# Hybrid attention and gated linear attention block: the store of the bias lines is issued from ScalarE's DMA queue

## The chip, the cores and the metric

The kernel runs on the 8 cores of one Trainium2 chip. Each core has TensorE (PE; its weight loads are shown as PEld), VectorE (DVE), ScalarE (ACT), GpSimd (POOL) and SyncE (SP), and 16 DMA engines that all queues of the core share. The metric is the device time of the slowest core in microseconds (us). Before the change it is 277.35 us, the median of 3 runs (276.94 to 279.07).

## The reference

One decoder block on x (2048 tokens, width 1024, float32). After an RMSNorm, one projection gives the queries, keys, values and gates of two head groups:

```
attn = sliding_window_attention(q_a, k_a, v_a, sinks, rel_bias) * silu(z_a)
gk   = log_sigmoid(r_g @ w_gate_up + b_gate) / 16
o    = gla_chunked(q_g, k_g, v_g, gk)          # state <- decay * state + k_to_end^T v, chunks of 64
gla  = rmsnorm(o, gla_norm_gain) * silu(z_g)
out  = rmsnorm(x + concat([attn, gla]) @ w_out, final_norm_gain)
```

The attention looks back over a window of 128 tokens. Its scores get a bias that depends on the head and on the distance alone: `rel_bias[t5_causal_bucket(dist)]`, with -1e30 outside the window. For one head, row i of the 128x256 bias tile is therefore one line of 384 numbers, shifted by i.

## The kernel before

**Tiles.** Each core owns two tiles of 128 tokens. It also runs over the 14 tiles that lie ahead of them, newest first, to get the state with which its gated linear attention starts. The 16 tiles are taken in 8 pairs, q = 0 to 7 (the loops `for q in range(PAIRS)` on each engine). Every tile is loaded twice by SyncE's DMA queue, transposed (`xt_raw`, 512 KB, L442) and as it is (`x_raw`, 512 KB, L455). In the program a load of `x_raw` for pair q+2 stands in turn q, and waits until VectorE has finished with the tile whose buffer it takes.

**The work of a pair.** TensorE projects keys and the low-rank gate (L1465), forms the gates (L1475, L1484), sums them (`sfx`, L1493 to L1503) and adds the product of the weighted keys with x to four banks (`m_bank`, L1519). ScalarE takes the squares of x (L711), copies and splits tiles (L698, L732), computes the exponentials (`e_w`, L771, and L739 to L747) and splits the weights (`w_slot` from `w_raw`, L414). VectorE makes the low halves of all splits (L424, L1022, L1042). GpSimd does the small norm steps (L573 to L581) and running sums.

**Weights.** `load_w` (L464) loads 512 KB pieces into two buffers of `w_raw`. A piece waits until VectorE has split the piece that had its buffer. `LOADS` says which pieces are issued in which turn, `PIECES` in which turn ScalarE splits them: one piece in turn 5, two in turns 6 and 7.

**The bias lines.** GpSimd builds `line` (8 heads x 384 numbers, one head in a partition) between its other steps (L614). One DMA (L510) stores each line 128 times to `bias_lines` in DRAM, 1,536 KB. After the 8 turns, eight DMAs (`load_bias`, L518) read it back with a stride that shifts row i by i numbers; GpSimd adds the penalty of the first core's missing keys (L661), and the scores take it from there. SyncE waits for the store with `line_stored` ahead of the first `load_bias`.

**Order.** Each engine's program is written out by hand, and each engine runs its own strictly in order. SyncE's program issues the loads and, at the end of turn 4, the store. A wait in it holds all DMAs behind it.

Of the kernel before, what the change touches and what calls it, by code (L numbers as in the profile page):

```python
# [27 lines left out]
P = 128  # L28
# [10 lines left out]
AH, AKV, AD = 8, 2, 64  # L39
# [42 lines left out]
def bucket_runs():  # L82

    runs = []
    for j in range(P, 2 * P):
        b = bucket(2 * P - 1 - j)
        if runs and runs[-1][2] == b:
            runs[-1][1] = j + 1
        else:
            runs.append([j, j + 1, b])  # L90
    return runs
# [16 lines left out]
def hybrid_block(nc, xt, x, halo, w_kr, w_groups, norm_gain, w_gate_up, b_gate, rel_bias, sinks, gla_norm_gain,  # L108
                 final_norm_gain, out):
    line_dram = nc.dram_tensor("bias_lines", (AH, P, 3 * P), F32)  # L110
    runs = bucket_runs()

    with ExitStack() as ctx:
# [6 lines left out]
        def sem(name):  # L120
            return ctx.enter_context(nc.semaphore(name))
# [47 lines left out]
        with ExitStack() as scope:  # L169
            def s1(name, shape, dt=F32):  # L170
                return sb(name, shape, dt, scope)
# [27 lines left out]
            line = s1("line", [AH, 3 * P])  # L199
# [60 lines left out]
        line_set = sem("line_set")  # L260
        line_stored = sem("line_stored")
# [146 lines left out]
        def split_hi(act, g, kts):  # L408

            if 0 in kts:  # L410
                w_free(act, g)
            for kt in kts:
                wait_w_loaded(act, g, kt)
                nc.scalar.activation(w_home(g)[:, 0, kt, :], w_raw_at(g, kt), ACT.Copy,  # L414
                                     scale=w_gain(g, kt)).then_inc(w_hi, 1)
# [20 lines left out]
        with nc.Block() as block:  # L436
            @block.sync
            def _(sp):
                def load_xt(i):
                    if i >= 3:  # L440
                        sp.wait_ge(xt_lo, i - 2)
                    sp.dma_start(xt_raw[:, i % 3], xt[i // 2, :, i % 2]).then_inc(xt_loaded[i % 3], 16)  # L442
# [5 lines left out]
                def load_x(i):  # L448
                    if i in (2, 3):
                        sp.wait_ge(w_lo, split_count(G_KR, 2 * i + 1))  # L450
                    if i >= 4:
                        sp.wait_ge(ss_ready, i - 3)
                    if i >= 6:
                        sp.wait_ge(x_lo, i - 5)
                    sp.dma_start(x_raw[:, i % 4], x[i // 2, :, i % 2]).then_inc(x_loaded[i % 4], 16)  # L455

                def load_w(g, kt):
                    n = w_piece(g, kt)
                    if g == G_KR:
                        dst = w_raw[:, n, :, 0:KR] if n < 2 else x_raw[:, n, 0:2 * KR].rearrange("p (k c) -> p k c", k=2)  # L460
                        sp.dma_start(dst, w_kr[:, kt:kt + 2, :]).then_inc(w_loaded[n] if n < 2 else wkr_loaded[n - 2], 16)
                        return
                    sp.wait_ge(w_lo, 2 * n - 2 if n >= 6 else split_count(G_KR, 2 * (n - 4) + 1))
                    sp.dma_start(w_raw[:, n % 2], w_groups[g - 1, :, kt:kt + 2, :]).then_inc(w_loaded[n % 2], 16)  # L464
# [27 lines left out]
                for q in range(PAIRS):  # L492
                    if 2 * q + 6 < STEPS:
                        load_xt(2 * q + 6)
                    if q == 0:
                        load_x(4)
                        load_x(5)
                    if q == 0:
                        load_xt(7)
                    for g, kt in LOADS[q]:  # L500
                        load_w(g, kt)
                    if q >= 1 and 2 * q + 7 < STEPS:
                        load_xt(2 * q + 7)
                    if q >= 1 and 2 * q + 4 < STEPS:
                        load_x(2 * q + 4)
                        load_x(2 * q + 5)
                    if q == 4:

                        sp.wait_ge(line_set, 2 + len(runs))
                        sp.dma_start(line_dram.ap(), line[:].unsqueeze(1).to_broadcast((AH, P, 3 * P)))\  # L510
                          .then_inc(line_stored, 16)
                for kt in range(0, KT, 2):
                    load_w(G_Q, kt)
                sp.wait_ge(line_stored, 16)
# [175 lines left out]
            def _(act):  # L690
                nc.scalar.preload_act_table_set("natural_log_exp_and_others")

                def xt_part_hi(i):

                    act.wait_ge(xt_loaded[i % 3], 16 * (i // 3 + 1))
                    if i >= 5:
                        act.wait_ge(kr_filled, i - 1)
                    nc.scalar.activation(xt_split(i)[:, 0], xt_raw[:, i % 3], ACT.Copy).then_inc(xt_hi, 1)  # L698
# [8 lines left out]
                def square_x(i):  # L707
                    act.wait_ge(x_loaded[i % 4], 16 * (i // 4 + 1))
                    if i >= 1:
                        act.wait_ge(ss_ready, i)  # L710
                    nc.scalar.activation(junk[:], x_raw[:, i % 4, :], ACT.Square,  # L711
                                         accum_out=ss[:, i:i + 1]).then_inc(ss_ready, 1)
# [14 lines left out]
                def x_part_hi(i):  # L727

                    act.wait_ge(x_loaded[i % 4], 16 * (i // 4 + 1))
                    if i >= 4:  # L730
                        act.wait_ge(m_filled, i - 3)
                    nc.scalar.activation(x_s[:, i % 2, 0, :], x_raw[:, i % 4, :], ACT.Copy).then_inc(x_hi[1], 1)  # L732
# [32 lines left out]
                def key_decays(q):  # L765

                    act.wait_ge(sfx_filled, q)
                    if q >= 2:
                        act.wait_ge(kw_ready, 2 * q - 2)
                    for s in range(2):  # L770
                        nc.scalar.activation(e_w[:, s], sfx[:, s * GKW:(s + 1) * GKW], ACT.Exp,  # L771
                                             scale=1.0 / GATE_NORM).then_inc(e_ready, 1)

                for q in range(PAIRS):
                    if q >= 2:
                        key_decays(q - 1)
                    if q == 2:
                        x_part_hi(3)
                    for g, kt in PIECES[q]:
                        split_hi(act, g, range(kt, kt + 2))  # L780
                    if 2 < q < PAIRS - 1:
                        square_x(2 * q + 2)
                    if q >= 2 and 2 * q + 4 < STEPS:
                        xt_part_hi(2 * q + 4)
                    act.wait_ge(rt_filled, q + 1)
                    if q >= 1:
                        act.wait_ge(gate_filled, q)
                    nc.scalar.activation(r_t[:], g_bank[:, 0:2 * P], ACT.Copy).then_inc(rt_hi, 1)
                    if q == PAIRS - 1:

                        act.wait_ge(fsum_ready, 2)
                        nc.scalar.activation(fexp[:], fsum[:], ACT.Exp, scale=1.0 / GATE_NORM).then_inc(fexp_ready, 1)
                        act.wait_ge(b_mid, 1)
                        nc.scalar.activation(e_up[:].rearrange("p j t i -> p (j t i)"),
                                             b_own[:].rearrange("p j t c i -> p (j t c i)"), ACT.Exp,
                                             scale=1.0 / GATE_NORM)
                        nc.scalar.activation(e_dn[:].rearrange("p j t i -> p (j t i)"),
                                             b_own[:].rearrange("p j t c i -> p (j t c i)"), ACT.Exp,
                                             scale=-1.0 / GATE_NORM).then_inc(decay_ready, 1)
                    if q == 1:  # L800
                        keys_out(3)
                    if q <= 2:
                        square_x(2 * q + 2)
                    elif q + 1 < PAIRS:
                        keys_out(2 * q + 2)
                    log_gate(q)
                    if q == 0:
                        xt_part_hi(6)
                        keys_out(2)
                        continue  # L810
                    if q + 1 < PAIRS:
                        square_x(2 * q + 3)
                    if q == 1:
                        keys_out(4)
                        keys_out(5)
                        continue
                    if 2 * q + 5 < STEPS:
                        xt_part_hi(2 * q + 5)
                    x_part_hi(2 * q + 1)
                    if q + 1 < PAIRS:  # L820
                        keys_out(2 * q + 3)
# [1050 lines left out]
```

## Time and profile before

| What | Value |
|---|---|
| device time, median of 3 runs | 277.35 us (276.94 to 279.07) |
| profiled execution: span from first to last instruction, slowest core (core 1) | 275.1 us |
| spans of the 8 cores | 269.4 to 275.1 us |
| PE busy | 227.7 us (83%) |
| DVE busy | 170.8 us (62%) |
| ACT busy | 148.5 us (54%) |
| POOL busy | 79.3 us (29%) |
| DMA queue of SyncE (q1) | 38.41 MB, 51.0% of 16 engines |

The profiled execution shows its span only; the runs count what lies around it too, and the three stand 1.8 to 4.0 us above that span. The page's second part cuts the span into 40 slices of 6.88 us and gives a digit for each: the busy tenths of an engine, of the granted TensorE clock (PEclk, 9 is full) and of the DMA engines. Slices 15 to 20 cover 96 to 138 us, the stretch that the rows below look at.

### The profile page before, as it was taken

What the parts mean: (1) busy time and instruction counts of PE and PEld (TensorE: products, weight loads), DVE (VectorE), ACT (ScalarE), POOL (GpSimd) and SP (SyncE); (2) the same over time, 40 slices, a digit from 0 to 9 for tenths busy, and PEclk for the clock granted to TensorE, in tenths of its full rate; (3) what the DMA queues carried; (4) which work ended last, traced back from release to release, by engine and by line L of the source; (5) the groups of instructions that cost most, each with busy time, mean ns of one, the idle gap of its engine ahead of it and who ended that gap; (6) DMA issues with size and microseconds to landing.
All of it is one profiled execution on the core that took longest, in us unless ns stands there. A gap on an engine that the chain in (4) does not pass through costs nothing.

```text
span 275.1 us, 4959 instructions; the slowest of 8 cores (269.4 to 275.1 us)
## 1 busy us (share of the span) xinstructions
PE 227.7 (83%) x1424; PEld 201.1 (73%) x1424; DVE 170.8 (62%) x290; ACT 148.5 (54%) x297; POOL 79.3 (29%) x140
## 2 busy tenths in 40 slices
PE   4695967898989999800399999989999999999990
PEld 4684966797978899800398899867998676788890
DVE  0642557869696989600478785454999766576423
ACT  3644754677483858100556445166694987467221
POOL 3012256949476535200152000030000124231101
PEclk9899799999999999975579999999999999999996
DMA  5989687474747445664500424755364250558011
GB/s 89 286 207 239 217 251 263 107 274 102 210 156 226 152 113 88 118 96 71 204 4 5 150 39 139 177 179 157 89 163 135 76 152 4 150 119 262 6 76 76
DMA packets 15823, 38.71 MB, mean 141 GB/s; under 512 B 3203, under 2 KB 7094, under 8 KB 15670
## 3 DMA queue, kind: packets, MB, share of 16 engines
q1 hardware_dynamic: 15798, 38.41, 51.0%
q8 instruction: 12, 0.20, 0.3%
q14 instruction: 13, 0.11, 0.1%
HBM read 35.78 MB, written 2.62 MB: 140 GB/s over the span
## 4 chain that ended last, share of the span: by engine, by line
PE 52%; DMA 20%; POOL 8%; SPq 6%; issue 5%; DVE 4%; ACT 3%; POOLq 0%; DVEq 0%; ACTq 0%
PE acc L1541 26%; DMA w_raw<-w_groups 11%; PE m_bank L1519 8%; DMA xt_raw<-xt 8%; POOL line L614 3%; PE m_bank L1585 2%; PE m_bank L1568 2%; SPq L455 2%; PE m_bank L1655 1%; PE sfx L1674 1%; PE m_bank L1635 1%; PE m_bank L1634 1%; POOL tot L600 1%; PE sfx L1703 1%; PE acc L1703 1%
## 5 line engine op out<-in xcount | busy, mean ns | idle before, releaser
L1541 PE MATMUL acc<-w_slot,xt_own 128*128 128x512 f32 x240 | 59.1, 397 | 1.2 <-ACT vb L939 1.2
L1541 PEld LDWEIGHTS acc<-w_slot,xt_own 128*128 128x128 f32 x240 | 44.0, 189 | 11.4 <-issue 2.5
L1519 PE MATMUL m_bank<-kw_s,x_s 128*128 128x256 f32 x336 | 46.1, 294 | 3.3 <-DVE kw_s L1113 3.2
L1519 PEld LDWEIGHTS m_bank<-kw_s,x_s 128*128 128x128 f32 x336 | 43.6, 201 | 4.8 <-issue 4.7
L414 ACT ACTIVATE w_slot<-w_raw,gain_col 128x512 fp32r<-128x512 f32 x40 | 26.4, 719 | 37.6 <-DMA w_raw<-w_groups 37.6
L424 DVE SCALAR_TENSOR_TENSOR w_slot<-w_raw,gain_col,w_slot 128x512 fp32r<-128x512 f32 x40 | 28.0, 745 | 30.1 <-ACT w_slot L414 30.0
L1465 PE MATMUL acc<-wkr,xt_s 128*128 128x272 f32 x240 | 33.2, 291 | 3.6 <-DVE xt_s L1022 2.8
L1465 PEld LDWEIGHTS acc<-wkr,xt_s 128*128 128x128 f32 x240 | 31.0, 188 | 4.8 <-issue 4.7
L573 POOL TENSOR_SCALAR ms<-ss 128x1 f32<-128x1 f32 x16 | 3.9, 243 | 74.4 <-ACT junk L711 74.1
L1484 PE MATMUL g_bank<-up_s,r_t 128*128 128x256 f32 x14 | 3.4, 327 | 21.3 <-DVE r_t L1153 21.3
L1022 DVE TENSOR_TENSOR xt_s<-xt_raw,xt_s 128x1024 fp32r<-128x1024 f32 x13 | 16.6, 1281 | 5.9 <-ACT xt_s L698 5.6
L1042 DVE TENSOR_TENSOR x_s<-x_raw,x_s 128x1024 fp32r<-128x1024 f32 x14 | 19.4, 1386 | 0.5
L711 ACT ACTIVATE junk<-x_raw 128x1024 bf16<-128x1024 f32 x16 | 16.8, 1050 | 3.6 <-DMA x_raw<-x 3.6
L1484 PEld LDWEIGHTS g_bank<-up_s,r_t 128*128 128x128 f32 x14 | 2.3, 206 | 22.0 <-issue 22.0
L1541 PE MATMUL acc<-w_slot,mix_t 128*128 128x512 f32 x72 | 17.1, 395 | 0.0
L614 POOL TENSOR_SCALAR line<-zline,rel_t 8x1 f32<-8x1 f32 (+11 forms) x32 | 16.4, 541 | 0.0
L1541 PEld LDWEIGHTS acc<-w_slot,mix_t 128*128 128x128 f32 x72 | 13.5, 188 | 3.1
L698 ACT ACTIVATE xt_s<-xt_raw 128x1024 fp32r<-128x1024 f32 x11 | 11.6, 1051 | 6.1 <-DMA xt_raw<-xt 6.1
L1465 PE MATMUL m_bank<-wkr,xt_s 128*128 128x272 f32 x72 | 11.3, 317 | 1.7 <-DVE xt_s L1022 1.7
L639 POOL TENSOR_TENSOR gate_s<-z_s,rden 128x512 f32<-128x512 f32 x2 | 2.4, 1197 | 35.7 <-ACT z_s L881 35.7
L576 POOL TENSOR_TENSOR rstd<-ms,neg_half 128x1 f32<-128x1 f32 x16 | 11.4, 713 | 2.7 <-POOL ms L573 0.5
L1465 PEld LDWEIGHTS m_bank<-wkr,xt_s 128*128 128x128 f32 x72 | 10.6, 214 | 1.9 <-issue 1.9
(204 smaller groups left out, 404.5 us busy)
## 6 DMA issues: line engine op xcount, KB each, us to landing
w_raw<-w_groups SPq DMA_DIRECT2D x28, 512.0 KB, 4.7
x_raw<-x SPq DMA_DIRECT2D x16, 512.0 KB, 7.1
xt_raw<-xt SPq DMA_DIRECT2D x14, 512.0 KB, 7.8
bias_lines<-line SPq DMA_DIRECT2D x1, 1536.0 KB
xt_raw<-xt SPq DMA_DIRECT2D x4, 256.0 KB, 6.6
bias<-bias_lines SPq DMA_DIRECT2D x8, 128.0 KB, 3.2
y<-x SPq DMA_DIRECT2D x1, 1024.0 KB, 8.6
out<-probs_t SPq DMA_DIRECT2D x2, 320.0 KB, 2.2
```

Of the source, the lines that this page charges most:

```text
L414: nc.scalar.activation(w_home(g)[:, 0, kt, :], w_raw_at(g, kt), ACT.Copy, scale=w_gain(g, kt)).then_inc(w_hi, 1)
L424: nc.vector.scalar_tensor_tensor(out=w_home(g)[:, 1, kt, :], in0=w_raw_at(g, kt), scalar=w_gain(g, kt), in1=w_home(g)[:, 0, kt, :].bitcast ...
L576: nc.gpsimd.tensor_tensor(rstd[:, cols], ms[:, cols], neg_half[:, 0:1], ALU.pow)\
L614: nc.gpsimd.tensor_scalar(line[:, a:b], zline[:, 0:b - a], rel_t[:, k:k + 1], None, ALU.add).then_inc(line_set, 1)
L698: nc.scalar.activation(xt_split(i)[:, 0], xt_raw[:, i % 3], ACT.Copy).then_inc(xt_hi, 1)
L711: nc.scalar.activation(junk[:], x_raw[:, i % 4, :], ACT.Square, accum_out=ss[:, i:i + 1]).then_inc(ss_ready, 1)
L1022: nc.vector.tensor_tensor(xt_split(i)[:, 1], xt_raw[:, i % 3], xt_split(i)[:, 0].bitcast(F32), ALU.subtract).then_inc(xt_lo, 1)
L1042: nc.vector.tensor_tensor(x_s[:, i % 2, 1, :], x_raw[:, i % 4, :], x_s[:, i % 2, 0, :].bitcast(F32), ALU.subtract).then_inc(x_lo, 1)
L1465: last = nc.tensor.matmul(dst, src[:, a, kt, :], wkr[:, w, kt, :], start=(kt == 0 and n == 0), stop=(kt == KT - 1 and n == 2))
L1484: last = nc.tensor.matmul(g_bank[:, n * 2 * P:(n + 1) * 2 * P], a, b, start=True, stop=True)
L1519: last = nc.tensor.matmul(m_bank[kt // 2][:, kt % 2 * GKW:kt % 2 * GKW + GKW], x_s[:, s, a, kt * P:(kt + 1) * P], kw_s[:, w, s, :], start= ...
L1541: last = nc.tensor.matmul(acc[b][:, :], src, w_home(g)[:, w, kt, :], start=(kt == 0 and n == 0), stop=(kt == KT - 1 and n == 2))
```

## The change

The store leaves SyncE's program, where it stood at the end of turn 4, and stands in ScalarE's program at the top of turn 5, ahead of `key_decays(4)`. It is the same DMA with the same wait for `line` and the same completion semaphore; SyncE still waits for that semaphore ahead of the loads of the bias.

```
@@ SyncE's program, at the end of a turn q
                         load_x(2 * q + 5)
-                    if q == 4:
-
-                        sp.wait_ge(line_set, 2 + len(runs))
-                        sp.dma_start(line_dram.ap(), line[:].unsqueeze(1).to_broadcast((AH, P, 3 * P)))\
-                          .then_inc(line_stored, 16)
                 for kt in range(0, KT, 2):
                     load_w(G_Q, kt)
                 sp.wait_ge(line_stored, 16)
@@ ScalarE's program
                 for q in range(PAIRS):
+                    if q == 5:
+
+                        act.wait_ge(line_set, 2 + len(runs))
+                        nc.scalar.dma_start(line_dram.ap(), line[:].unsqueeze(1).to_broadcast((AH, P, 3 * P)))\
+                            .then_inc(line_stored, 16)
                     if q >= 2:
                         key_decays(q - 1)
```

On SyncE, before, the store stood between two loads of x and the next piece of weights (from the end of turn 4 into turn 5):

```order
L455 DMA x_raw<-x 128x1024 x2
L510 DMA bias_lines<-line 1024x1x384
L464 DMA w_raw<-w_groups 128x1024
L455 DMA x_raw<-x 128x1024 x2
L464 DMA w_raw<-w_groups 128x1024 x6
```

Now the same place reads:

```order
L455 DMA x_raw<-x 128x1024 x2
L464 DMA w_raw<-w_groups 128x1024
L455 DMA x_raw<-x 128x1024 x2
L464 DMA w_raw<-w_groups 128x1024 x6
```

Nothing else moved on SyncE. On ScalarE, from the end of turn 4 into turn 5, before (`kx` are the keys of a prefix tile, `e_w` their decay, `w_slot` the split weights, `junk,ss` the squares of x):

```order
L732 ACTIVATE x_s<-x_raw 128x1024
L725 ACTIVATE kx<-acc,rr 128x256
L771 ACTIVATE e_w<-sfx 128x256 x2
L414 ACTIVATE w_slot<-w_raw,gain_col 128x512 x2
L711 ACTIVATE junk,ss<-x_raw 128x1024
```

Now (the lines of ScalarE's functions are 5 lower, behind the five that SyncE lost):

```order
L727 ACTIVATE x_s<-x_raw 128x1024
L720 ACTIVATE kx<-acc,rr 128x256
L773 DMA bias_lines<-line 1024x1x384
L766 ACTIVATE e_w<-sfx 128x256 x2
L414 ACTIVATE w_slot<-w_raw,gain_col 128x512 x2
L706 ACTIVATE junk,ss<-x_raw 128x1024
```

The store stands between the last keys of turn 4 and the exponentials of the suffix sums. The order on TensorE, VectorE and GpSimd is the same.

## Rows read from the trace of the kernel before

**Rows 1.** The page's head, and TensorE's busy tenths in the 40 slices.

```profile
span 275.1 us, 4959 instructions; the slowest of 8 cores (269.4 to 275.1 us)
...
PE   4695967898989999800399999989999999999990
```

**Rows 2.** Chain that ended last, 88 to 152 us: start, us, what.

```profile
100.35 31.55 DMA w_raw<-w_groups
```

**Rows 3.** Waits, 90 to 140 us: total, times, longest (us).

```profile
ACT w_slot L414 <- DMA w_raw<-w_groups: 20.8, 1, 20.8
...
PE g_bank L1484 <- DVE r_t L1153: 19.0, 1, 19.0
```

**Rows 4.** The same wait of TensorE on core 5.

```profile
PE g_bank L1484 <- DVE r_t L1153: 20.6, 1, 20.6
```

**Rows 5.** Timeline of SyncE's queue in narrow windows: start, us, line, operation, tiles.

```profile
96.53 0.33 SPq L455 DMA_DIRECT2D x_raw<-x  x1
...
96.96 0.80 SPq L510 DMA_DIRECT2D bias_lines<-line  x1
...
100.35 6.55 SPq L464 DMA_DIRECT2D w_raw<-w_groups  x1
...
107.06 3.72 SPq L455 DMA_DIRECT2D x_raw<-x  x1
```

**Rows 6.** DMA, 98 to 131 us: queues, then issues with KB and us to landing.

```profile
DMA packets 1508, 3.33 MB, mean 101 GB/s; under 512 B 58, under 2 KB 1082, under 8 KB 1507
...
q8 instruction: 1, 0.02, 0.2%
...
w_raw<-w_groups SPq DMA_DIRECT2D x2, 512.0 KB, 26.2
x_raw<-x SPq DMA_DIRECT2D x2, 512.0 KB, 24.8
```

**Rows 7.** The same of 60 to 90 us.

```profile
x_raw<-x SPq DMA_DIRECT2D x3, 512.0 KB, 4.6
w_raw<-w_groups SPq DMA_DIRECT2D x3, 512.0 KB, 5.5
```

**Rows 8.** Stretches: length, busy us PE, PEld, DVE, ACT, POOL; clock, DMA share, GB/s.

```profile
83.00:90.00 7.00, 6.53 (x54) 6.41 (x54) 4.67 (x9) 2.45 (x6) 4.05 (x10) 1.00 0.63 207
...
122.00:130.00 8.00, 0.00 (x0) 0.00 (x0) 0.00 (x0) 0.00 (x0) 0.00 (x0) 0.50 0.46 55
```

**Rows 9.** Timeline of TensorE, 90 to 175 us: start, us, line, tiles; idle before it.

```profile
102.02 0.41 PE L1484 MATMUL g_bank<-up_s,r_t 128*128 128x256 f32 x2
102.27 3.04 PE L1519 MATMUL m_bank<-kw_s,x_s 128*128 128x256 f32 x24
...
135.41 0.77 PE L1484 MATMUL g_bank<-up_s,r_t 128*128 128x256 f32 x2 [18.98 <-DVE r_t L1153]
135.97 5.29 PE L1519 MATMUL m_bank<-kw_s,x_s 128*128 128x256 f32 x24
```

**Rows 10.** Timeline of ScalarE, 90 to 140 us.

```profile
93.66 0.48 ACT L725 ACTIVATE kx<-acc,rr 128x256 f32<-128x256 f32 x1 [0.23 <-DVE r_s L1052]
94.77 0.66 ACT L771 ACTIVATE e_w<-sfx 128x256 f32<-128x256 f32 x2 [0.64 <-PE sfx L1503]
...
104.63 1.04 ACT L711 ACTIVATE junk<-x_raw 128x1024 bf16<-128x1024 f32 x1
...
131.98 1.33 ACT L414 ACTIVATE w_slot<-w_raw,gain_col 128x512 fp32r<-128x512 f32 x2 [20.84 <-DMA w_raw<-w_groups]
```

**Rows 11.** Timeline of VectorE, 90 to 140 us.

```profile
103.95 1.22 DVE L1042 TENSOR_TENSOR x_s<-x_raw,x_s 128x1024 fp32r<-128x1024 f32 x1
...
113.12 1.40 DVE L424 SCALAR_TENSOR_TENSOR w_slot<-w_raw,gain_col,w_slot 128x512 fp32r<-128x512 f32 x2
```

**Rows 12.** Timeline of GpSimd, 75 to 210 us: the last lines.

```profile
82.26 3.85 POOL L614 TENSOR_SCALAR line<-zline,rel_t 8x1 f32<-8x1 f32 x8
```

**Rows 13.** Timeline of SyncE's queue, 60 to 200 us: the loads of the bias.

```profile
170.28 4.55 SPq L518 DMA_DIRECT2D bias<-bias_lines  x8
```

## The prediction

> **What bounds the kernel now.** I read the page's slices first. TensorE is busy 8 or 9 tenths nearly everywhere from slice 7 on, except for a hole: slices 18 and 19 show 0 and slice 20 shows 3 [rows 1]. So TensorE sets the pace, and the hole is the one large thing beside it. The chain of waits says what fills it: one DMA of weights, issued at 100.35 us, is on the chain for 31.55 us [rows 2]. The waits give its cost at each engine: ScalarE waits 20.8 us for that piece of weights, and TensorE 19.0 us for what comes out of it through `r_t` [rows 3]. The hole is on all cores; core 5 shows 20.6 us [rows 4].
>
> Is 31.55 us the length of that transfer? No. In a stretch with no store, 512 KB of weights land in 5.5 us and of x in 4.6 us [rows 7]. In the stretch of the hole, pieces of the same size take 26.2 and 24.8 us [rows 6]. SyncE's queue shows what stands ahead of them: the store, issued at 96.96 us for 0.80 us. The next issue, of weights, takes 6.55 us and the one after it 3.72 us, where an ordinary one takes 0.33 us [rows 5]: the queue is so full that it takes nothing in. While all engines rest, the DMA engines move 55 GB/s at a share of 0.46, so 0.46 * 16 = 7.4 of them are at work. Between 83 and 90 us it is 207 GB/s at 0.63 [rows 8]. 1,082 packets under 2 KB fit the store's 1,024 rows of 1,536 B [rows 6]. At 55 GB/s its 1.573 MB take 28.6 us. Issued at 97, it ends at some 126 to 130 us, just before ScalarE goes on at 131.98 [rows 10].
>
> So the reading is: the store runs slowly on half of the DMA engines, and each load issued behind it waits for it on that half. The store itself isn't urgent. Its reader, the loads of the bias, stands at 170.28 us [rows 13].
>
> **The change part by part.**
>
> (1) *The store is no longer ahead of the loads in SyncE's queue.* Of SyncE's program one issue of 0.80 us goes; SyncE isn't what ends a wait there, so this is worth nothing by itself. What counts is the order of the packets. With the store in a queue of its own, can the loads pass its waiting rows? The trace before has only one data queue, so I bound it. The one end: not at all, and the stall stays. The other end: row by row, and TensorE's 18.98 us [rows 9] go. I take the other end. The nearest row is the packet of instructions, from another queue (q8), that passed within the store's stretch at 0.2% of 16 engines over 33 us, 1.06 us for 16 KB [rows 6]. It wasn't held for 25 us as the loads were, though its row doesn't say on which DMA engine it ran.
>
> The Trainium skill ("DMA: Bandwidth & Descriptors", section on queues, rings and completion order) states that SyncE and ScalarE each own one row of queues, and that each DMA engine goes round between the rows it has work for, a packet at a time. No row of this trace shows it; by that rule the full gain stands. The same page speaks against the change in another section ("Issuing engines are not separate DMA queues"): which engine issues saves only issue time. By that sentence alone the sum would be 0.80 us off the path, thus nothing; it is the last rival below.
>
> (2) *What is late next, once the hole is gone.* The store still shares 8 DMA engines with the loads. One row of it costs 28.6 us / 128 = 0.22 us, and a load has 128 rows over 16 engines, 8 each. One row of the store between every two rows of a load adds 8 * 0.22 = 1.8 us. So a load takes 4.6 + 1.8 = 6.4 us for x and 7.3 us for weights. Against the dates:
> - x of tile 13, issued at 96.53 [rows 5], lands at 103; its square stands at 104.63 [rows 10].
> - The weights issued at 100.35 land at 107.7; ScalarE wants them at 131.98 - 20.84 = 111.14 [rows 10].
> - x of tile 14 waits for VectorE at 103.95 + 1.22 = 105.17 [rows 11], lands at 111.6; its square follows the two split pieces, at 111.14 + 1.33 = 112.5.
> - The weights of turn 7 are issued when VectorE has split the pieces before, at 113.12 + 1.40 = 114.5 [rows 11] and at about 116. They share the DMA engines and land by some 122 and 124. A turn lasts 116.4 - 102.02 = 14.4 us (from L1484 [rows 9] to the place where TensorE stopped, 135.41 - 18.98), so the second is wanted at 111.14 + 14.4 = 125.5 and the first 1.3 us earlier.
>
> All are in time, the closest by about 1 us. I take 0 here, and keep the late case as a rival. TensorE would go on at about 116.4, where it stopped: 135.41 - 18.98. VectorE has two more halves of weights in a row there (1.4 us) ahead of the low part of `r_t`; I count 0.2 us for them.
>
> (3) *TensorE's clock.* In the hole the granted clock falls to 0.50 [rows 8], the 1.2 GHz level, after TensorE has done nothing, and the first work behind it is slow: 24 matmuls take 5.29 us where 24 of the same line took 3.04 at full clock, and two of L1484 take 0.77 instead of 0.41 [rows 9]. Without the hole the clock has no reason to fall: (5.29 - 3.04) + (0.77 - 0.41) = 2.6 us less.
>
> (4) *ScalarE issues the store.* GpSimd has finished the line at 82.26 + 3.85 = 86.1 [rows 12], so the added wait finds it done. ScalarE is free at 93.66 + 0.48 = 94.14, and its next step starts at 94.77, for it waits 0.64 us for TensorE [rows 10]. An issue of 0.80 us with a little ahead of it ends at 95.05: `e_w` is 0.3 us late, and on through `kx` and `kw_s` TensorE too. Bounds: 0 if the issue is an ordinary 0.33 us, and 6.55 - 0.64 = 5.9 us if ScalarE is held at the issue as SyncE was held with a full queue [rows 5]. I take 0.3, since ScalarE's queue is empty and the very same issue took 0.80.
>
> (5) *The bias.* All of it moves 21 us forward, so its loads are due at 170.28 - 21 = 149. The store starts at 94.5, needs 28.6 us and gives way to six loads of 8 rows at about 0.2 us each (207 GB/s over 10 busy engines is 20.5 GB/s, 4 KB in 0.2 us), 9.6 us. It ends at 133, 16 us ahead. Cost 0, covered by that much.
>
> **Sum:** -19.0 + 0.2 - 2.6 + 0.3 = -21.1 us. Against the profiled execution, 275.1 - 21.1 = 254.0 us of span on the same core. The median of the runs stands 2.25 us above that span, and I leave this as it is: 277.35 - 21.1 = 256.3 us. Core 1 has nearly the shortest hole; if another core were the slowest in a run, the hole would be up to 20.6, so 254.6 us.
>
> **Rivals.**
>
> *Loads pass, but not row by row* (0.19, with the held issue of part 4). If the DMA engines share by bytes, 4096 / 1536 = 2.7 rows of the store stand between two of a load, and it takes 4.8 us more instead of 1.8. Tile 14 is then 2 us late and the weights of turn 7 are 3 or 4 us late. For: dates as close as 1 us. Against: each late load slips only once. Time 258 to 262; the held issue gives 256.3 + 5.6 = 261.9.
>
> *Served in order of arrival, slower than before* (0.05). If a DMA engine finishes what reached it first, whatever the queue, the loads still wait for the store, which is now issued at 94.2 instead of 96.96. Then x of tile 13 (96.53) is caught behind it too, which was ahead of it before. ScalarE stops at 104.63 instead of 111.14, and goes on when the store has ended and that x has landed. The store ends 2.8 us earlier than before, and it no longer has that tile's rows ahead of it: about 127.5. The place reached at 131.98 before is reached at 127.5 + (111.14 - 104.63) = 134.0: 2.0 us slower, 279.4 us. It decides where x of tile 13 takes more than 8 us. Against it is the packet of q8.
>
> *The bias is late* (0.02). If the loads hold the store back so much that it takes over 55 us, the scores wait. 10 us over would give 266.
>
> *Nothing gained* (0.04). Who issues doesn't matter, and the loads and the store hinder each other as before: 276.5 to 277.5 us.
>
> **Numbers.** My forecast has 0.70, with its own range from 254.3 to 258. The predicted time is 256.3 us. With most of the late loads the range is 254.3 to 262.0 and leaves out under 2 in 10. A measurement tells about 1% (2.8 us) from no change. Faster by over 1%: 0.70 + 0.19 + 0.02 = 0.91. Within 1%: 0.04 and most of the 0.05, 0.07. Slower: 0.02, if the caught tile costs more than I worked out.
>
> **What would show it.** Part 1: no wait of over 2 us for `w_raw` or `x_raw` at ScalarE between 95 and 130, SyncE's issues there at 0.33 us, and loads landing in 6 to 8 us; slices 18 to 20 at 8 or 9. Part 3: a granted clock of 1.00 all through. Part 4: an issue of about 0.8 us in ScalarE's queue at 94. Part 5: the loads of the bias follow the last product at about 149, with SyncE not waiting for the store. I am wrong if x of tile 13 takes over 8 us, or if the hole opens again between 112 and 126 in front of `w_raw` or x of tile 14.

## The result: 267.26 us, 3.2% faster, half of what was forecast

The changed kernel takes 267.26 us (median of 3 runs, 267.03 to 269.97) where the kernel before takes 277.35. The ratio is 0.968, with a 95% interval from 0.962 to 0.974. That is 10.1 us less; the forecast was 21.1 us less, 256.3 us, with a range that ended at 262.0. In some executions the cores of one die run at a lower granted clock and take some per cent longer; such runs are left out of every ratio, and e7 and e10 below have too few others to give one.

The page of the changed kernel shows the answer to [rows 1]. Its slowest core is now core 7:

```profile
span 265.5 us, 4959 instructions; the slowest of 8 cores (258.9 to 265.5 us)
...
PE   4497776898989989609979999999999999999990
...
PEclk9989799799999999966999999999999999999996
...
q1 hardware_dynamic: 14766, 36.83, 47.6%
q10 hardware_dynamic: 1032, 1.57, 4.9%
```

A hole is still there, in slice 17 (6) and slice 18 (0), half as long as before (9.1 us instead of 19.0), and the clock still falls in it. The new queue q10 is ScalarE's: 1.57 MB in 1,032 packets, the store and nothing else (1,024 rows, and one short packet for each of 8 DMA engines).

The chain of waits (start, us, what) says what fills the hole now, as [rows 2] did before:

```profile
97.24 17.23 DMA x_raw<-x
...
120.65 10.54 DMA x_raw<-x
```

The first is the load of x of tile 13. The waits between 85 and 150 us (total, times, longest) show its cost, as [rows 3] did:

```profile
ACT junk L706 <- DMA x_raw<-x: 9.9, 2, 9.2
...
PE acc L1465 <- DVE xt_s L1022: 9.1, 1, 9.1
```

ScalarE waits 9.2 us for the x of tile 13, where it waited 20.8 for weights, and TensorE 9.1 instead of 19.0. The timeline of ScalarE has the moment, and the issue of the store:

```profile
94.36 0.47 ACT L720 ACTIVATE kx<-acc,rr 128x256 f32<-128x256 f32 x1 [0.23 <-DVE r_s L1052]
94.44 1.13 ACTq L773 DMA_DIRECT2D bias_lines<-line  x1
...
114.60 1.06 ACT L706 ACTIVATE junk<-x_raw 128x1024 bf16<-128x1024 f32 x1 [9.18 <-DMA x_raw<-x]
```

SyncE's queue is no longer held. Its issues in narrow windows, to be set beside [rows 5]:

```profile
97.24 0.33 SPq L455 DMA_DIRECT2D x_raw<-x  x1
...
101.06 0.47 SPq L464 DMA_DIRECT2D w_raw<-w_groups  x1
...
105.96 0.33 SPq L455 DMA_DIRECT2D x_raw<-x  x1
```

The loads themselves are late all the same. These are the DMA rows (KB, us to landing) of one load each: the x issued at 91.7, ahead of the store, the x issued at 97.2, the weights at 101.1 and the x at 106.0:

```profile
x_raw<-x SPq DMA_DIRECT2D x1, 512.0 KB, 4.8
...
x_raw<-x SPq DMA_DIRECT2D x1, 512.0 KB, 17.2
...
w_raw<-w_groups SPq DMA_DIRECT2D x1, 512.0 KB, 15.9
...
x_raw<-x SPq DMA_DIRECT2D x1, 512.0 KB, 13.3
```

So the store in its own queue holds each load for some 9 to 13 us instead of until its own end. The load of tile 13 was ahead of the store in the old order; now it is the first one behind it, and it has the tightest date of all.

**Where the time went.** The starts of `e_w` in ScalarE's timeline mark the turns. Core 1 of each kernel; the last columns are turns 5, 6 and 7:

| kernel | turn 5 | turn 6 | turn 7 |
|---|---|---|---|
| before | 14.5 us | 36.1 us | 13.6 us |
| changed | 22.4 us | 17.0 us | 14.6 us |
| store in 8 spread pieces (e2, below) | 14.5 us | 14.6 us | 14.6 us |

Against the clean row, the changed kernel loses 7.9 us in turn 5, the wait for tile 13, and 2.4 us in turn 6. The windows (length, busy us of PE, PEld, DVE, ACT, POOL, granted clock, DMA share, GB/s) explain the second:

```profile
98.00:109.00 11.00, 10.53 (x85) 10.25 (x84) 8.34 (x15) 4.20 (x8) 1.58 (x4) 1.00 0.69 122
110.50:118.50 8.00, 0.00 (x0) 0.00 (x0) 1.19 (x2) 3.76 (x7) 2.15 (x5) 0.75 0.50 141
119.00:125.00 6.00, 5.75 (x26) 5.78 (x27) 6.00 (x11) 3.27 (x6) 3.78 (x6) 0.52 0.60 93
```

TensorE did nothing from 110.5 to 118.5, and its first work behind that ran at a granted clock of 0.52, the 1.2 GHz level. 24 matmuls of L1465 take 5.72 us there; 27 of them take 3.94 us at full clock in turn 5 of the same trace:

```profile
95.16 3.94 PE L1465 MATMUL acc<-wkr,xt_s 128*128 128x272 f32 x27
...
119.25 5.72 PE L1465 MATMUL acc<-wkr,xt_s 128*128 128x272 f32 x24 [9.07 <-DVE xt_s L1022]
```

24 at full clock would be 3.94 * 24 / 27 = 3.5 us, so the slow clock costs 2.2 of the 2.4 us. (The turns are core 1's, these rows core 7's, whose turn 6 took 17.1 us.)

### The profile page after: what moved, and what is told of

It is laid out like the page before. It is cut to its first block, busy times and chain, and to the rows that moved or that the text cites. A ratio compares the mean times of both kernels' runs of the same rounds, so it can differ in the third digit from the quotient of the medians.

```text
span 265.5 us, 4959 instructions; the slowest of 8 cores (258.9 to 265.5 us)
## 1 busy us (share of the span) xinstructions
PE 228.3 (86%) x1424; PEld 202.2 (76%) x1424; DVE 170.6 (64%) x290; ACT 148.1 (56%) x297; POOL 79.8 (30%) x140
## 3 DMA queue, kind: packets, MB, share of 16 engines
q10 hardware_dynamic: 1032, 1.57, 4.9%
## 4 chain that ended last, share of the span: by engine, by line
PE 42%; DMA 27%; POOL 9%; DVE 7%; issue 6%; ACT 5%; SPq 2%; POOLq 0%; ACTq 0%; DVEq 0%
PE acc L1541 21%; DMA x_raw<-x 13%; DMA xt_raw<-xt 9%; PE m_bank L1519 4%; DMA w_raw<-w_kr 4%; POOL line L609 3%; DVE x_s L1042 2%; PE m_bank L1585 2%; PE m_bank L1568 2%; SPq L513 2%; DMA w_raw<-w_groups 2%; PE m_bank L1655 1%; PE sfx L1674 1%; POOL rstd L571 1%; PE m_bank L1635 1%
## 5 line engine op out<-in xcount | busy, mean ns | idle before, releaser
L1541 PEld LDWEIGHTS acc<-w_slot,xt_own 128*128 128x128 f32 x240 | 43.9, 188 | 10.5 <-issue 1.6
L1465 PE MATMUL acc<-wkr,xt_s 128*128 128x272 f32 x240 | 36.8, 311 | 13.4 <-DVE xt_s L1022 12.9
L1519 PE MATMUL m_bank<-kw_s,x_s 128*128 128x256 f32 x336 | 43.8, 285 | 4.1 <-DVE kw_s L1113 4.1
L1465 PEld LDWEIGHTS acc<-wkr,xt_s 128*128 128x128 f32 x240 | 34.5, 208 | 14.6 <-issue 14.6
L1519 PEld LDWEIGHTS m_bank<-kw_s,x_s 128*128 128x128 f32 x336 | 41.4, 191 | 5.3 <-issue 5.3
L568 POOL TENSOR_SCALAR ms<-ss 128x1 f32<-128x1 f32 x16 | 5.2, 325 | 66.3 <-ACT junk L706 66.2
L1541 PE MATMUL acc<-w_slot,mix_t 128*128 128x512 f32 x72 | 17.1, 395 | 0.0
L1052 DVE TENSOR_SCALAR r_s<-acc,rstd 128x48 f32<-128x48 f32 x12 | 3.2, 267 | 19.8 <-POOL rr L576 19.8
L1541 PEld LDWEIGHTS acc<-w_slot,mix_t 128*128 128x128 f32 x72 | 13.5, 188 | 3.1
L609 POOL TENSOR_SCALAR line<-zline,rel_t 8x1 f32<-8x1 f32 (+11 forms) x32 | 15.3, 508 | 0.0
L656 POOL TENSOR_SCALAR bias<-bias,pen 128x1024 f32<-128x1024 f32 x1 | 2.9, 2879 | 31.6 <-DMA bias<-bias_lines 31.6
L1465 PE MATMUL m_bank<-wkr,xt_s 128*128 128x272 f32 x72 | 11.1, 313 | 0.6 <-DVE xt_s L1022 0.6
L1103 DVE TENSOR_TENSOR kx<-kx,e_w 128x256 f32<-128x256 f32 x14 | 8.8, 668 | 3.4 <-ACT e_w L766 3.4
```

The costliest lines, as they stand in the source:

```text
L609: nc.gpsimd.tensor_scalar(line[:, a:b], zline[:, 0:b - a], rel_t[:, k:k + 1], None, ALU.add).then_inc(line_set, 1)
L1103: nc.vector.tensor_tensor(keys[:, s], keys[:, s], e_w[:, s], ALU.mult).then_inc(kw_ready, 1)
L1465: last = nc.tensor.matmul(dst, src[:, a, kt, :], wkr[:, w, kt, :], start=(kt == 0 and n == 0), stop=(kt == KT - 1 and n == 2))
L1519: last = nc.tensor.matmul(m_bank[kt // 2][:, kt % 2 * GKW:kt % 2 * GKW + GKW], x_s[:, s, a, kt * P:(kt + 1) * P], kw_s[:, w, s, :], start= ...
L1541: last = nc.tensor.matmul(acc[b][:, :], src, w_home(g)[:, w, kt, :], start=(kt == 0 and n == 0), stop=(kt == KT - 1 and n == 2))
```

## The experiments

The theory after the result, called D (depth) in the expectations: when a second queue's load comes to a DMA engine, a certain number of the store's rows are already in line there, and the load waits for all of these. A first estimate of the number, which the expectations use: the store is busy for 0.224 us with a row; tile 13 took 17.2 us to landing, and about 4 us is the load alone (4.8 us in the row ahead of the store, up to 5.5 in [rows 7]). That leaves 13.2 us, 59 rows.

The number is somewhat smaller when it is counted. On each of its 8 DMA engines the store starts a row every 0.25 us (32 packets of q10 in the 1 us from 97 to 98), which makes 13.2 us 53 rows. And from the issue of tile 13's load at 97.24 to 110.73 us, 13.5 us later, the queues moved this (packets, MB, share; core 7):

```profile
q10 hardware_dynamic: 436, 0.67, 45.4%
q1 hardware_dynamic: 216, 0.79, 18.6%
```

A load has 64 rows and 8 short packets for each half of the DMA engines, 72 packets. 216 is three times 72: the halves of tile 13, of the weights and of tile 14 on the engines that the store doesn't use. No row of their other halves has begun, while 436 / 8 = 54.5 rows of the store have (up to 57 on the other cores). So the number is some 55. That these rows had been taken in by the DMA engine is the reading; what the trace shows is the count.

### e1: the store in 8 pieces, issued back to back

```
# ScalarE, top of turn 5
for j in range(8):
    nc.scalar.dma_start(line_dram.ap()[:, 16*j:16*j+16, :],
                        line[:].unsqueeze(1).to_broadcast((AH, 16, 3*P))).then_inc(line_stored, 16)
```

> The store in 8 DMAs of 16 copies each, all issued by ScalarE at the top of turn 5, back to back. Theory D (depth): a DMA engine that serves two queues has already taken in about 60 rows of the store when a load arrives, whatever DMA these rows belong to, and a load waits 60 * 0.224 = 13 us behind them. Then the cut changes nothing: x of tile 13 takes 16 to 18 us, hole of 8 to 10 us, ratio to before as with the change, 0.965, or up to 4 us longer for seven more issues at ScalarE (268 to 271 us). Rival W (whole DMA): an engine goes on to the other queue when a DMA is through. Then a load waits for 16 rows at most, 3.6 us, the hole closes, and the time is 256 to 261 us.

Measured: 280.63 us, ratio 1.011 (1.006 to 1.016), 1.1% slower than before. Neither D nor W foretold it. The waits of core 1, 88 to 118 us, and two of its issues tell why:

```profile
ACT e_w L773 <- issue: 23.9, 1, 23.9
...
PE m_bank L1524 <- DVE kw_s L1118: 21.8, 1, 21.8
...
91.21 0.53 ACTq L764 DMA_DIRECT2D bias_lines<-line  x1
...
95.42 3.80 ACTq L764 DMA_DIRECT2D bias_lines<-line  x1
...
x_raw<-x SPq DMA_DIRECT2D x1, 512.0 KB, 8.9
```

ScalarE was held at its own issues. The first took 0.53 us, and from the third on each took some 3.2 to 4.1 us; 16 rows at 0.25 us are 4.0 us, so each piece seems to wait until as many rows have left ahead of it. All eight together held ScalarE, and with it `e_w` and TensorE, for 24 us. Part 4 of the prediction had named this mechanism and put it at 5.9 us at most; a burst of issues makes it 24. The load of tile 13 is informative too (last row): it lands after 8.9 us, not 17. It was issued at 94.01, when only two pieces were in line and the third was held at its issue: 34 rows less some 8 done, about what e6 below has in line where its load lands after 8.4 us. So the number of rows ahead is what was in line at that moment, if that is less than some 55, and 55 is a ceiling and not a fixed wait. For this landing alone W does as well (3.6 us and the load's own 4 to 5); but by W the load of the changed kernel, whose store is one DMA, would have waited for all 128 rows, over 30 us, and it landed after 17.2.

### e2: the same 8 pieces, spread over turns 5 to 7

```
SPREAD = {(5,0):[0], (5,1):[1], (5,2):[2], (6,0):[3], (6,1):[4], (6,2):[5], (7,0):[6], (7,1):[7]}
# (turn, place): top; ahead of the wait for r_t; behind log_gate
for j in SPREAD.get((q, 0), []):
    store_chunk(j)
```

> The same 8 DMAs of 16 copies, issued by ScalarE at three places of turns 5 and 6 and two of turn 7 (top, ahead of the wait for r_t, behind the logarithms). Theory D: never more than 16 or 32 rows are taken in, a load waits 3.6 to 7 us at most, no hole over 2 us, 255 to 259 us. Rival S (share): the store's rows slow the loads on the shared DMA engines as long as any of them is under way, however they are cut; the store's 29 us of rows then cost as much as with the change, 264 to 268 us.

Measured: 257.13 us, ratio 0.928 (0.924 to 0.932). It is faster than both kernels. As many bytes are stored from the same queue, and while a piece runs alone it moves 49 GB/s as the store of the changed kernel does, so the rival S falls: it expected 264 us or more. What costs is what is in line at once; all 128 copies in small pieces take no longer than an eighth of them does in e3 (258.97 us). TensorE's slices have no hole:

```profile
PE   4796696888898999999899999999999999999990
```

### e3 and e4: 16 copies instead of 128

```
line_dram = nc.dram_tensor("bias_lines", (AH, 16, 3 * P), F32)
...
def load_bias(a, cols, loaded):      # 16 tokens, all heads; 8 DMAs as before
    sp.dma_start(bias[16*a:16*a+16, :, 0:cols],
                 bass.AP(line_dram, P - 1 - 16*a, [[3*P - 1, 16], [16*3*P, AH], [1, cols]]))
```

e3 stores from ScalarE's queue at the place of the change, e4 from SyncE's queue at the place of before.

> Only 16 copies of each line are stored (192 KB instead of 1,536), from ScalarE's queue at the same place; the bias is read back 16 tokens at a time for all heads, again in 8 DMAs. D, W and S all expect the hole closed, and this run gives the time without it: 255 to 258 us by the sum of the prediction (19.0 us of hole and 2.6 us of slow clock). If it stays over 262, the sum was wrong at another place too (clock, VectorE in turns 5 and 6, the bias).

> The same small store from SyncE's queue at its old place. D expects no hole from it: the load behind it waits for 16 rows, 3.6 us, and had 3 to 4 us to spare, so 255 to 259 us, as from ScalarE's queue within 1%. The rival, that a store in the loads' own queue is what costs (the queue, not its length), expects 270 us or more.

Measured: e3 258.97 us, ratio 0.932 (0.927 to 0.938); e4 257.86 us, ratio 0.928 (0.924 to 0.933). e3 lies 1 us above its expected range. With a short store the queue makes no difference that can be told. Without the hole 18.8 us (e3) and 19.9 us (e4) are gained against the runs of before beside them, where the sum of the prediction has 21.1 for the whole hole: right within 1% of the kernel's time, a little too high.

### e5 and e6: 64 and 32 copies

The same edit with 64 copies (2 DMAs read back) and 32 (4 DMAs), from ScalarE's queue.

> 64 copies of each line (768 KB) from ScalarE's queue at the same place, read back in 2 DMAs of 64 tokens. Theory D (depth): a load waits behind all rows of the store that its DMA engine has taken in, up to about 60. With 64 rows in line, 8 of them done when the load of tile 13 comes, it still waits some 56 rows, 12.5 us, lands after 15 to 17 us and the hole of 8 to 9 us in turn 5 stays; turn 6 is clean, since the store is over: 264 to 267 us. Rival H (half): a load waits for half of what is left of the store. Then it is 28 rows, 6.3 us, and no hole: 257 to 260 us.

> 32 copies of each line (384 KB) from ScalarE's queue at the same place, read back in 4 DMAs. D: 33 rows less 8 done are 25, 5.6 us and 2 to 3 us of its own: tile 13 lands 8 to 9 us after its issue, at most 1 us late: 257 to 260 us. H: 12 rows, 2.7 us, lands after 5 to 6 us, 256 to 259 us. Its landing times tell more than its time.

Measured: e5 267.72 us, ratio 0.968 (0.962 to 0.974), as the change itself; e6 255.73 us, ratio 0.924 (0.918 to 0.929). e5's median lies 0.7 us above the range of D, e6's 1.3 us below it, but its tile 13 lands after 8.4 us, inside D's 8 to 9 and outside H's 5 to 6. The load of tile 13 on core 1 of each kernel, issued 2.7 to 2.8 us behind the store, is the clearest row of the study. In the order 16, 32, 64 and 128 copies:

```profile
x_raw<-x SPq DMA_DIRECT2D x1, 512.0 KB, 4.9
...
x_raw<-x SPq DMA_DIRECT2D x1, 512.0 KB, 8.4
...
x_raw<-x SPq DMA_DIRECT2D x1, 512.0 KB, 16.1
...
x_raw<-x SPq DMA_DIRECT2D x1, 512.0 KB, 17.2
```

From 16 to 32 copies, 16 rows more: 3.5 us, 0.22 a row. From 32 to 64, 32 rows more: 7.7 us, 0.24 a row. From 64 to 128, 64 rows more: 1.1 us (0.2 to 1.9 us on the other cores). The wait grows row by row and then stops; the rival H (half of what is left) expected no hole and 257 to 260 us for 64 copies and falls. Counted as above, from the issue of tile 13's load at 93.80 to 107.51 us, the trace of e5 has 437 packets of the store and again 216 of loads: the ceiling of 55 rows is reached with 64 copies already.

One rival had no run of its own: that only the first 55 rows of a store go ahead, and that loads take turns with it from then on. The changed kernel's trace settles it. Core 7 issues its next load of x at 120.65, when 777 packets of the store have started, 97 rows on each engine, and 255 are left, 32 rows. Loads had been taking turns with the store until 119 us. This one lands after 10.5 us all the same, 2.7 us behind the store's last row, and from 124 to 125 us the store runs alone:

```profile
x_raw<-x SPq DMA_DIRECT2D x1, 512.0 KB, 10.5
...
q10 hardware_dynamic: 32, 0.05, 44.8%
```

So each load waits anew for what is in line at its issue. Whether the ceiling is one of rows or of bytes stays open, since all rows of these stores have 1,536 B.

One expectation failed: turn 6 of e5 was to be clean, and it is 17.3 us as in the change. The slow clock behind the hole, which I had left out there, accounts for it.

### e7: the whole store, half a turn later in the program

```
+ if q == 5: (the store)             # ScalarE, ahead of act.wait_ge(rt_filled, q + 1)
```

> The whole store of 128 copies, issued by ScalarE half a turn later in turn 5, ahead of its wait for r_t, where it is idle for 2 us anyway. D: x of tile 13 has passed and is not held. The weights issued 1 to 2 us later wait 13 us and land at about 15 us, 4 to 5 us late; x of tile 14 is issued 5 us behind them and comes 1 us or so after them. One hole of 4 to 7 us in turn 6 instead of 9 in turn 5: 261 to 265 us. The rival, that the store costs the same wherever it stands, expects 266 to 268 us.

One run, 267.69 us, can be compared. It lies above D's 261 to 265 and in the rival's range of 266 to 268, but it is a single one, and the time settles nothing. The trace shows where the hole went (core 1, clock 0.97):

```profile
ACT w_slot L414 <- DMA w_raw<-w_groups: 6.8, 2, 6.2
...
PE g_bank L1484 <- DVE r_t L1153: 5.6, 1, 5.6
...
w_raw<-w_groups SPq DMA_DIRECT2D x1, 512.0 KB, 17.0
...
x_raw<-x SPq DMA_DIRECT2D x1, 512.0 KB, 6.2
```

Tile 13 passes in 6.2 us: its load is issued 0.5 us behind the store and ahead of the store's first row, so that few rows can be in line. The weights behind it take 17.0 us: the hole has moved to turn 6 and is 5.6 us long instead of 9. The place of the hole and its length are as D expected. Turns 5 to 7 of core 1 take 50.3 us together, where the changed kernel's take 54.0 and e2's 43.7. The place of the store gives each load a different slack, and the first load that finds the store in line sets the hole. The two issues of interest lie closer together than the program's text suggests: relative to `e_w`, the store was issued only 2.6 us later than in the change (1.3 us behind its start instead of 1.3 us ahead), since the issue doesn't wait for the work that ScalarE still has in hand (94.44 against `kx` from 94.36 to 94.83 in the rows of the result).

### e8: 8 pieces, spread, from SyncE's queue

```
if q == 4: store_chunk(0)            # the old place
if q == 5: store_chunk(1), (2), (3)  # behind the weights and each x
if q == 6: store_chunk(4)            # behind the weights
...                                  # 5, 6 and 7 behind the next three loads of weights
```

> All 128 copies in 8 DMAs of 16, from SyncE's queue, the first at the store's old place, the others one behind each of the next loads. D: what counts is how many rows of the store are ahead of a load at once, 17 here, 3.8 us, not whose queue they are in: 256 to 260 us, as with the spread store from ScalarE. The rival, that the loads' own queue must be kept clear of the store, expects 265 us or more.

Measured: 255.61 us, ratio 0.926 (0.920 to 0.931). The rival's 265 us or more falls, and a second queue isn't needed. With e6 it is the fastest of the study, but the intervals of the ratios of e2, e3, e4, e6 and e8 (0.924 to 0.932) overlap, so none of the five is told apart from its next.

### e9, e10, e11: the lines in more partitions

```
rel_t, line, zline: AH * REP partitions       # REP = 2 (e9) or 4 (e10, e11)
nc.scalar.dma_start(line_dram.ap().rearrange("h (r j) c -> (h r) j c", r=REP),
                    line[:].unsqueeze(1).to_broadcast((AH * REP, P // REP, 3 * P)))
```

> As the changed kernel, but the line of each head lies in two partitions (16 instead of 8), and each is stored 64 times: the store has an outer dimension of 16 and runs on 16 DMA engines, 64 rows each, the same 128 copies in all. Theory L (length of the line ahead on a DMA engine): 53 rows are left when x of tile 13 is issued. If a row still takes 0.22 us, tile 13 lands after 15 to 17 us and the hole in turn 5 stays: 264 to 268 us. The rival, that the trouble is the use of half the DMA engines (rows take 0.13 us once all work), expects the load to land after 9 to 11 us and 256 to 261 us.

> The same with four partitions for a head, 32 in all, 32 copies each, again 16 DMA engines and 64 rows each. If the rows are slow because four DMA engines at a time read partitions that lie together, they should now take about 0.13 us, the time that a row of the store took in the changed kernel when it alternated with rows of loads. Then 43 rows of 0.13 us are ahead of tile 13: it lands after 9 to 10 us, within 1 us of its date: 256 to 260 us. If a row takes 0.22 us whatever its partition, the hole stays: 264 to 268 us.

> The store from 32 partitions in SyncE's queue at its old place, as before the change otherwise. With rows of 0.13 us, 65 of them are over in 8.5 us; the weights issued 3.4 us behind land 9 to 10 us after their issue, 1 us before they are wanted: 255 to 260 us, so the queue doesn't matter. If rows take 0.22 us: 14.5 us, the weights are 4 to 5 us late, 260 to 265 us.

Measured: e9 266.60 us, ratio 0.958 (0.951 to 0.964); e11 258.99 us, ratio 0.932 (0.926 to 0.938). e10 has a median of 262.29; the two runs that can be compared are 259.67 and 263.52, one in the expected range of 256 to 260 and one above it. The windows 98 to 104 us of e9 and of e10, core 1:

```profile
98.00:104.00 6.00, 6.00 (x52) 6.00 (x51) 5.34 (x8) 2.23 (x4) 0.00 (x0) 1.00 0.91 99
...
98.00:104.00 6.00, 5.38 (x42) 5.00 (x41) 5.82 (x10) 3.87 (x7) 4.32 (x6) 1.00 0.91 191
```

Now nearly all 16 DMA engines are at work (0.91, against 0.46 in [rows 8]). But from 16 partitions they move 99 GB/s: 99 / (16 * 0.91) = 6.8 GB/s each, so an engine is still busy for 0.226 us with a row of 1,536 B. From 32 partitions it is 191 GB/s, 13.1 GB/s each, 0.117 us a row. The load of tile 13 follows the row time: 17.7 us in e9, 10.7 us in e10:

```profile
x_raw<-x SPq DMA_DIRECT2D x1, 512.0 KB, 17.7
...
x_raw<-x SPq DMA_DIRECT2D x1, 512.0 KB, 10.7
```

With e9 the whole load is held, in e5 only the half on the store's 8 engines; it makes no difference to the reader, who needs all of it. So using all DMA engines doesn't help by itself; the rival of e9 falls. What counts is rows in line times the time of a row. e10's tile 13 lands 1 us later than I expected, and turns 5 and 6 grow by 1.7 us each. In e11 the weights behind the store take 9.6 us, as expected, and no turn is longer than 14.6 us.

## Why the prediction was wrong, point by point

**The reading of the hole was right.** Store and loads in line on half of the DMA engines: e2, e3, e4, e6 and e8 close the hole by making the line short, from either queue. Priced as a whole, parts 1 to 4 gave 21.1 us; e2 against the runs of before on its own chip is 277.80 - 257.13 = 20.7 us, e3 18.8 us.

**The step that failed** is the overlap of loads and store, "row by row". Part 1 took it as the end of its bounds, and part 2 priced it: "one row of the store between every two rows of a load adds 8 * 0.22 = 1.8 us", all loads in time, 0 in the sum. The measured delay of tile 13 was 17.2 - 4.0 = 13.2 us. The alternation itself exists; here are the DMA rows (packets, MB, share) of 112 to 118 us in the changed kernel:

```profile
q1 hardware_dynamic: 175, 0.65, 26.3%
q10 hardware_dynamic: 175, 0.27, 24.1%
```

175 packets of the one and 175 of the other. But it holds only for what comes in while both queues have work. I took it for the waiting time of a load that arrives late, and there the rows already in line, about 55 of them, come first.

The Trainium skill ("DMA: Bandwidth & Descriptors", section on queues, rings and completion order) says that an engine goes round between its queues and drains a whole packet of one, typically some 9 to 17 descriptors and at most 64, before it switches. That both queues move in this stretch agrees with it; how many rows go in one turn these counts don't tell, as the profile counts each row as a packet. The prediction read the page's packet as one row, and its "by that rule the full gain stands" doesn't follow from the page. An estimate from the page's sizes at 0.25 us a row has a load wait 2.3 to 4.3 us for a typical packet and 16 us for the longest. The measurement fits neither: the first load waited 13.2 us, too long for a typical packet, and landed at 114.5; the two behind it landed at 117.0 and 119.3, each some 2.4 us after the one before, too soon for turns of 64 rows.

With the measured hole of 9.1 us at TensorE and its 2.2 us of slow clock in place of the 0, the sum is 21.1 - 9.1 - 2.2 = 9.8 us of gain; 10.1 was measured.

**The rivals.** "Loads pass, but not row by row" (0.19) foresaw a part of the gain, but not why: I built it on a share by bytes (4.8 us more a load, with tile 14 and the weights late) and so ended it at 262. The load that was late is that of tile 13. "Served in order of arrival" named the caught tile and the sign by which to tell it, over 8 us for tile 13. That sign came; the rival's time of 279 didn't, since the load waited for 55 rows of the store and not for all 128. What happened lies between the two: order of arrival up to a ceiling. The packet of q8 that I took as evidence against it proved nothing, as its row doesn't say how long it had waited. "Nothing gained" (0.04), with the sentence of the Trainium skill behind it that only issue time is saved, falls by the measurement: it left 0.80 us of issue off the path, and the kernel gains 10.1.

**Part 1**: confirmed as far as SyncE's issues go, 0.33 to 0.47 us instead of 6.55 and 3.72, but not for the landings.

**Part 3** failed with part 2: a hole of 9 us lets the clock fall too, and the 2.6 us that were to be saved were paid again as 2.2.

**Part 4** held. The issue took 1.13 us on core 7, at 94.44, while `kx` was still at work; `e_w` came 0.88 us after the last step instead of 0.64, 0.24 us more where the sum has 0.3. Its upper bound held for this kernel only (e1).

**Part 5** held. The loads of the bias follow at 161.5 us on core 7, behind the last products, and SyncE shows no wait for the store. The store's own length was read too short: the 55 GB/s of [rows 8] have loads in their last 2 us. From 122 to 128 us, alone, the store of before moves 50 GB/s, and 1.573 MB at that rate take some 31 us and not 28.6. The sum of the forecast doesn't use it.

## What to carry to other kernels

Moving a long transfer to another queue frees the issuing engine and the order of issues, but not the line at the DMA engines: a load that comes behind it still waited for up to some 55 of its rows here, 13 us. Ask of the load with the tightest date how many rows are in line at its issue, and how long one takes; then cut the transfer into pieces with loads between them, or make it smaller; which queue it is in made no difference in that case (e2 against e8, e3 against e4). Don't issue the pieces back to back, since the issuing engine then stands still (24 us in e1).

## What the runs showed of the hardware

- A load issued behind a store in another queue waited for the store's rows in line, 0.22 to 0.25 us each, up to about 55 of them (4.9, 8.4, 16.1 and 17.2 us to landing at 16, 32, 64 and 128 rows; 436 and 437 packets of the store on 8 engines ahead of the first held row).
- While both queues had work, as many packets of the one went as of the other (175 and 175 in 6 us).
- A DMA's issue took longer while many rows were in line: 3.2 to 4.1 us each for pieces of 16 rows at ScalarE, 3.7 to 6.6 us for loads behind the store at SyncE, where 0.33 us is usual. One DMA of 128 rows took 1.13 us to issue where 8 of 16 rows took 24 us.
- The rate of the store went with the partitions it read: 49 GB/s from 8, 99 from 16, 191 from 32. The Trainium skill ("SBUF — State Buffer", section on door 1, the DMA port swizzle) has partitions reach DMA through ports of 27.2 GB/s, and of the first 32 partitions four neighbours share one. An estimate from that is 54, 109 and 218 GB/s for 2, 4 and 8 ports; times the 0.90, 0.91 and 0.91 of the time that the engines at work were busy it is 49, 99 and 198. The traces agree within 4%.
- The Trainium skill ("DMA: Bandwidth & Descriptors", section on why a DMA increments its semaphore by 16) ties the number of DMA engines to the outermost sizes of a transfer. The traces agree: a share of 0.46 with an outermost 8, and 0.91 with 16 and 32.
